# RWKV-7 chunk inverse on 32x32 array tiles, its transposed copy made by VectorE

### Which function is being tuned?

```python
def step(s, inp):
    r_t, w_t, k_t, v_t, kk_t, a_t = inp
    sa = jnp.einsum('bhvk,bhk->bhv', s, -kk_t)
    s = s * w_t[:, :, None, :] + sa[..., None] * (kk_t * a_t)[:, :, None, :] + v_t[..., None] * k_t[:, :, None, :]
    return s, jnp.einsum('bhvk,bhk->bhv', s, r_t)
s_fin, o = lax.scan(step, s0.astype(f32), (tm(r), tm(decay), tm(k), tm(v), tm(kk), tm(a)))
```

### What was edited?

T is kept in 32x32 blocks (`t_m` is 128 x 8 x 32). Four levels work on four diagonal 32x32 blocks of the array; XT is gone, and VectorE makes the transposed copy with its 32x32 transpose (`ttb`) once a level. The products of alpha and beta in the other order are gone, too, as is the mask `pair_ts`: the start matrix comes from the masked beta product by folding the two diagonal blocks together. The last level, which fills the off-diagonal block, is two products on 32x32 blocks, with all value products between them. Beta's and kappa's products now come ahead of the transposes of the keys, in other banks.

```diff
-        self.levels = 5 if prompt else 2
+        self.levels = 4 if prompt else 2
+        self.blocks = [2 * c + k for c in self.halves for k in range(2)]
...
 # GpSimd
-                    pool.wait_ge(ev["t_init"], i + 1)
+                    pool.wait_ge(ev["beta_sb"], i + 1)
                     for n in range(1, t.levels):
-                        pool.tensor_tensor(abm[n][0:T], ab[0:T], e.lv[0:T, n:n + 1, :].to_broadcast((T, H, C)), ALU.mult).then_inc(ev["abm"], 1)
+                        pool.tensor_tensor(abm[n][0:T], a_blocks[0:T], fold_lv[0:T, n:n + 1, :].to_broadcast((T, H, B)), ALU.mult).then_inc(ev["abm"], 1)
...
 # VectorE, start of the tile (the two t_m, w_z and t_t steps of before are gone)
+                        ch.after(tt(half(ab[rows], par), both(BETA_BANKS, par, rows)[:, :, 0], mb(t.strict, rows), ALU.mult))
+                    ch.wait()
+                    ch.after(dve.tensor_scalar(a_blocks[rows], ab[rows, :, 0:B], of_block[0][rows], None, ALU.mult))
+                    ch.wait()
+                    ch.after(dve.scalar_tensor_tensor(a_blocks[rows], ab[rows, :, B:C], of_block[1][rows], a_blocks[rows], ALU.mult, ALU.add))
+                    ch.wait()
+                    ch.after(tt(ttb[rows], a_blocks[rows], folded(fold_pair), ALU.mult))
+                    tt(abm[0][rows], a_blocks[rows], fold_lv[rows, 0:1, :].to_broadcast((T, H, B)), ALU.mult).then_inc(ev["abm0"], 1)
+                    ch.wait()
+                    ch.after(tt(ttb[rows], ttb[rows], folded(fold_eye), ALU.add))
+                    ch.wait()
+                    dve.transpose(tm[rows].rearrange("p h k -> p (h k)"), ttb[rows].rearrange("p h k -> p (h k)")).then_inc(ev["tm_init"], 1)
...
 # VectorE, in a level
-                            tt(tt_[rs, hs], tt_[rs, hs], q4(bank)[rs], ALU.subtract).then_inc(ev["ttn"], 1)
+                            tt(tm[rows, hs], tm[rows, hs], q4b(TXB[q])[rows], ALU.subtract).then_inc(ev["tmn"], 1)
+                        if n < t.levels - 1:
+                            dve.transpose(ttb[rows].rearrange("p h k -> p (h k)"), tm[rows].rearrange("p h k -> p (h k)")).then_inc(ev["ttn"], 1)
+                            continue
...
+                        for r in t.blocks:
+                            to, k = r ^ 2, r % 2
+                            mm = dve.transpose(tt_[B * to:B * to + B, :, B * k:B * k + B], tm[B * r:B * r + B])
...
 # TensorE
+                    def block(bank, r, col, l, x, h, to=None):
+                        o = r if to is None else to
+                        return mm_(Q[bank][B * o:B * o + B, col:col + B], l[B * r:B * r + B, h, :], x[B * r:B * r + B, h, :], **one)
...
-                    product(PAIR_BANKS, 0, C, alpha, beta, (0, 1))
-                    product(PAIR_BANKS, 4 * C, C, beta, alpha, (1, 0)).then_inc(ev["prod_mm"], 1)
+                    if t.prompt:
+                        product2(BETA_BANKS, beta).then_inc(ev["prod_mm"], 1)
+                        product2(KAPPA_BANKS, kappa).then_inc(ev["prod_mm"], 1)
...
-                                for c in t.halves:
-                                    mm = quad(XB[q], c, 1 - c, (h % 4) * C, abm[n], tm, h, **one)
+                                for r in t.blocks:
+                                    mm = block(XB[q], r, (h % 4) * B, abm[n], tm, h)
...
-                                        tx = quad(TXB[q], 1 - c, c, (h % 4) * C, tt_, xm, h, **one)
-                                    xt = quad((LAST_XTB if last and t.prompt else XTB)[q], 1 - c, 1 - c, (h % 4) * C, xm, tt_, h, **one)
+                                for r in t.blocks:
+                                    mm = block(TXB[q], r, (h % 4) * B, ttb, xb, h)
...
+                    if t.prompt:
+                        fill(f"X{n}")
+                                for c in t.halves:
+                                    mm = block(LAST_XB[q], 2 * c, (h % 4) * B, ab[:, :, B:C], tm, h, 3 - 2 * c)
+                        pe.wait_ge(ev["prod_sb"], i + 1)
+                        for h in range(H):
+                            value(h, O_BANKS, rk, (0, 1))
+                            mm = value(h, Y_BANKS, ak, (1, 0))
+                        pe.wait_ge(ev["ttn"], turned_at(t, n - 1))
+                                for c in t.halves:
+                                    mm = block(LAST_XB[q], 3 - 2 * c, (h % 4) * B, xb, tt_[:, :, B:C], h, 2 - 2 * c)
```

More of the change, by code:

```diff
@@ L150, in gpsimd @@
         for t, v in ((e.ones_bd, 1.0), (e.lv, 0.0), (e.up_strict, 1.0), (e.up_incl, 1.0),
-                     (e.pair_st, 0.0), (e.pair_ts, 0.0), (e.s_strict, 1.0), (e.s_incl, 1.0), (e.eye2, 0.0),
+                     (e.pair_st, 0.0), (e.s_strict, 1.0), (e.s_incl, 1.0), (e.eye2, 0.0),
                      (e.keep_p, 1.0), (e.keep_s, 1.0), (e.seq_of, 1.0)):
@@ L175, in gpsimd @@
             select(e.pair_st[h0:h0 + C, :].rearrange("p (q h) -> p q h", h=2)[:, :, 1], 0, [[-2, C // 2]], 1, -1.0, ALU.not_equal)
-            select(e.pair_ts[h0:h0 + C, :].rearrange("p (q h) -> p q h", h=2)[:, :, 0], -1, [[-2, C // 2]], 1, -1.0, ALU.not_equal)
         ch.wait()
@@ L1060 @@
 OUT_AT = 2 * KT
-PAIR_BANKS, BETA_BANKS, KAPPA_BANKS = (3, 5), (1, 2), (4, 0)
-XB, TXB, XTB = (1, 2), (3, 5), (4, 0)
-LAST_XTB, Y_BANKS, O_BANKS, S_BANK, TW_BANK = (1, 2), (3, 5), (4, 0), 1, 2
+BETA_BANKS, KAPPA_BANKS = (1, 2), (3, 5)
+XB, TXB = (4, 0), (1, 2)
+LAST_XB, Y_BANKS, O_BANKS, S_BANK, TW_BANK = (1, 2), (3, 5), (4, 0), 1, 2
+B = C // 2
 LORA, BONUS_BANK, SSQ_BANK, ON_BANK, V_BANK, BC_BANK, KC_BANK = (3, 5), 2, 1, 4, 0, 4, 0
@@ L1130, in phase_rwkv @@
         (ab, rb), (ak, rk) = ([x[:, :, z] for z in range(2)] for x in (by_beta, by_kappa))
-        tm, tt_, xm = (heads3(n) for n in ("t_m", "t_t", "x_m"))
-        abm_all = sb("ab_levels", [P, 5, H, C])
-        abm = [abm_all[:, n] for n in range(5)]
+        tm = sb("t_m", [P, H, B])[:, :, :]
+        tt_, xm = (heads3(n) for n in ("t_t", "x_m"))
+        xm_cols = xm.rearrange("p h k -> p (h k)")
+        xb = xm_cols[:, 0:H * B].rearrange("p (h k) -> p h k", k=B)
+        abm_all = sb("ab_levels", [P, 4, H, C])
+        part = lambda at: abm_all[:, at // 2].rearrange("p h k -> p (h k)")[:, (at % 2) * H * B:(at % 2 + 1) * H * B].rearrange("p (h k) -> p h k", k=B)
+        abm, a_blocks, ttb = [part(n) for n in range(4)], part(6), part(7)
+        fold_lv, fold_pair, fold_eye = e.lv[:, 0:4, 0:B], e.pair_st[:, 0:B], e.eye2[:, 0:B]
+        of_block = [e.eye2[:, B + k:B + k + 1] for k in range(2)]
         s_a, s_b, s_d = e.s_a[:, :, :], sb("s_b", [P, 4, HD])[:, :, :], sb("s_decayed", [P, 4, HD])[:, :, :]
@@ L1203, in phase_rwkv @@
             "raw_loaded", "pm", "shift", "tanh", "lora_mm", "gates", "sq", "ssq_mm", "floor", "root", "cs", "decay", "kf", "feat",
-            "bonus", "turned", "turned_sb", "prod_mm", "t_init", "tm_init", "prod_sb", "abm", "abm0", "x_mm", "x_sb",
+            "bonus", "turned", "turned_sb", "prod_mm", "beta_sb", "tm_init", "prod_sb", "abm", "abm0", "x_mm", "x_sb",
             "tx_mm", "tmn", "xt_mm", "ttn", "y_mm", "y_sb", "values_mm", "z0_mm", "rho_mm", "w_even", "w_odd", "w_sample", "tw_mm", "nz_sb", "s1_mm", "s_sb",
@@ L1220, in q4, with q4b @@
             return Q[q][:, cols:cols + 4 * C].rearrange("p (h t) -> p h t", h=4)
+        def q4b(q):
+            return Q[q][:, 0:4 * B].rearrange("p (h t) -> p h t", h=4)
         def half(x, par):
@@ L1228, in level_at, with turned_at @@
             return (t.i * 5 + n) * 2 + (q + 1)
+        def turned_at(t, n):
+            return t.i * 6 + n + 1
         up_banks = [fps[0], fps[1], Q[0], Q[1]]
@@ L1500, in body @@
                     for n in range(t.levels):
-                        last = t.prompt and n == t.levels - 1
-                        if not last:
-                            evacuate(f"X{n}")
+                        evacuate(f"X{n}")
                         for q in range(2):
                             act.wait_ge(ev["x_mm"], level_at(t, n, q))
-                            act.activation(xm[t.turned, 4 * q:4 * q + 4], q4(XB[q])[t.turned], ACT.Copy).then_inc(ev["x_sb"], 1)
-                        if last:
-                            evacuate(f"X{n}")
+                            act.activation(xb[0:T, 4 * q:4 * q + 4], q4b(XB[q])[0:T], ACT.Copy).then_inc(ev["x_sb"], 1)
+                    if t.prompt:
+                        for q in range(2):
+                            act.wait_ge(ev["x_mm"], level_at(t, t.levels, q))
+                            for c in t.halves:
+                                r0 = slice(C * (1 - c) + B, C * (1 - c) + C)
+                                cp = act.activation(xb[r0, 4 * q:4 * q + 4], q4b(LAST_XB[q])[r0], ACT.Copy)
+                            cp.then_inc(ev["x_sb"], 1)
+                        evacuate(f"X{t.levels}")
                     if not t.prompt:
@@ L1804, in body @@
                         dve.sem_inc(ev["ar_sb"], 1)
-                    def pairs(at, par, rows):
```

(126 more changed lines are left out.)

### What does the profiler show before the change?

One profiled execution on the slowest core, in us unless ns is written; L12 is line 12 of the kernel. 1 busy time (PEld: TensorE's weight loads), 2 busy tenths in 40 slices (PEclk: granted clock), 3 DMA queues, 4 the chain that ended last, 5 costly groups with the idle time before them and its releaser, 6 DMA issues.

```text
span 1349.9 us, 31146 instructions
## 1 busy us (share of the span) xinstructions
PE 1290.6 (96%) x13512; PEld 1179.4 (87%) x13512; DVE 783.1 (58%) x1486; ACT 440.4 (33%) x783; POOL 399.5 (30%) x406
## 2 busy tenths in 40 slices
PE   5899999999999999999999999999999989999997
PEld 4898999999988989898898989999986688898885
DVE  6386748364636647382746647383634548889222
ACT  7122122222525234252524334252524421123211
POOL 7228557372230313022121313122110043244000
PEclk8899999999999999999999999999997999999999
DMA  8241444334622213231222213231124485465211
GB/s 235 74 124 44 109 136 124 90 99 104 162 75 81 74 48 96 62 99 60 70 70 84 74 46 99 62 86 61 51 103 160 112 264 169 129 190 189 94 71 39
DMA packets 167721, 139.01 MB, mean 103 GB/s; under 512 B 34143, under 2 KB 156688, under 8 KB 167456
## 3 DMA queue, kind: packets, MB, share of 16 engines
q1 hardware_dynamic: 157314, 119.69, 30.2%
q10 hardware_dynamic: 10270, 17.32, 4.2%
HBM read 91.36 MB, written 42.34 MB: 99 GB/s over the span
## 4 chain that ended last, share of the span: by engine, by line
PE 70%; DVE 14%; ACT 5%; issue 3%; DMA 2%; ACTq 1%; POOL 1%; SPq 0%; DVEq 0%
PE f_ps L365 11%; PE f_ps L367 9%; PE f_ps L366 9%; PE q L2340 7%; PE proj_ps L365 4%; PE proj_ps L366 4%; PE proj_ps L367 4%; PE q L366 2%; PE q L367 2%; PE q L365 2%; DVE early L2053 2%; PE f_ps L2230 2%; ACT L1428 1%; PE q L2409 1%; DVE up_gu L2051 1%
## 5 line engine op out<-in xcount | busy, mean ns | idle before, releaser
L365 PE MATMUL f_ps<-h_hi,fw_hi 128*128 128x384 f32 (+1 forms) x968 | 332.7, 344 | 9.7 <-DVE ak_rk L1839 4.3
L367 PE MATMUL f_ps<-h_hi,fw_lo 128*128 128x384 f32 (+1 forms) x968 | 315.8, 326 | 0.0
L366 PE MATMUL f_ps<-h_lo,fw_hi 128*128 128x384 f32 (+1 forms) x864 | 281.4, 326 | 0.0
L1354 POOL TENSOR_TENSOR fw_lo<-fw,fw_hi 128x1024 fp32r<-128x1024 f32 x46 | 111.4, 2422 | 535.4 <-ACT fw_hi L1413 535.4
L365 PEld LDWEIGHTS f_ps<-h_hi,fw_hi 128*128 128x128 f32 x968 | 181.5, 188 | 23.8 <-issue 6.8
L367 PEld LDWEIGHTS f_ps<-h_hi,fw_lo 128*128 128x128 f32 x968 | 181.8, 188 | 0.0
L366 PEld LDWEIGHTS f_ps<-h_lo,fw_hi 128*128 128x128 f32 x864 | 162.4, 188 | 1.7 <-issue 1.7
L1428 ACT ACTIVATE f_out<-f_ps 128x384 f32<-128x384 f32 (+1 forms) x108 | 51.1, 473 | 244.8 <-PE f_ps L367 238.6
L1858 DVE TENSOR_TENSOR t_m<-t_m,q 128x256 f32<-128x256 f32 (+1 forms) x66 | 27.6, 418 | 157.5 <-PE q L2340 157.5
L365 PE MATMUL proj_ps<-h_hi,fw_hi 128*128 128x384 f32 (+1 forms) x336 | 114.4, 340 | 1.1 <-PEq L231 1.1
L366 PE MATMUL proj_ps<-h_lo,fw_hi 128*128 128x384 f32 (+1 forms) x336 | 111.2, 331 | 0.0
(11 more groups left out here) (436 smaller groups left out, 2844.0 us busy)
## 6 DMA issues: line engine op xcount, KB each, us to landing
fw<-in_w_in_dram SPq DMA_DIRECT2D x50, 512.0 KB, 4.4
projected<-f_out SPq DMA_DIRECT2D x72, 192.0 KB, 2.0
f_out<-projected SPq DMA_DIRECT2D x48, 192.0 KB, 2.7
projected<-proj_out SPq DMA_DIRECT2D x16, 544.5 KB, 4.8
raw<-projected SPq DMA_DIRECT2D x7, 838.5 KB, 6.6
projected<-f_out SPq DMA_DIRECT2D x36, 160.0 KB, 1.8
branch_z<-projected ACTq DMA_DIRECT2D x8, 544.0 KB, 5.8
xt<-in_x_prompt_dram SPq DMA_DIRECT2D x8, 512.0 KB, 5.9
```

The source lines that it names most:

```text
L365: pe.matmul(out, whi, xhi, start=first, stop=False)
L366: pe.matmul(out, whi, xlo, start=False, stop=False)
L367: return pe.matmul(out, wlo, xhi, start=False, stop=last)
L1354: pool.tensor_tensor(wlo[:, g % 2], wst[:, g % 2], whi[:, g % 2].bitcast(F32), ALU.subtract).then_inc(fw_lo, 1)
```

### How long did it take before?

| what | value |
|---|---|
| median of 3 runs | 1349.09 us (1345.49 to 1350.9) |
| the profiled execution's own time | 1351.65 us |
| its span | 1349.9 us, granted TensorE clock 0.981 |
| TensorE busy | 1290.6 us, 96% |
| VectorE / ScalarE / GpSimd busy | 783.1 (58%) / 440.4 (33%) / 399.5 us (30%) |
| the chain that ended last | TensorE 70%, VectorE 14%, ScalarE 5% |

### What was expected?

TensorE, 96% busy, was taken to bound the kernel. Certain savings of 2.6 us a tile (21 us), up to 56 us with the levels; a bit over a third of the disputed part made 33 us: 1316 us, range 1293 to 1338.

### Faster or slower?

Change in run time: -3.2%.

The kernel after the change takes 1304.92 us (median of 4 runs, 1303.47 to 1307.1) against 1347.91 us before (1345.49 to 1350.9, 4 runs). The ratio is 0.9681, 95% interval 0.9656 to 0.9707: 43 us, or 3.2%, faster. The forecast was 1316 us, with a range of 1293 to 1338.

A forecast was written before the change was run, and what follows sets the result against it.

The forecast's parts named there:

- TensorE bounds the kernel: Whole kernel: TensorE is 96% busy and in order, so the gain is its time saved per prompt tile, times eight.
- If columns bind: Four levels' products: each falls from 1.1 to 0.55 us, saving 4.4 us a tile.
- if instructions bind: Rival in the four levels: instructions can't follow faster than now, products stay 1.1 us, nothing gained; no separate chance given.
- the feared way to slower: Levels' products: 32x32 blocks don't overlap, 1.9 us each, 0.8 us more per product, about 1380 us; slower overall 0.08.
- The size of this term: Four levels' products: up to 4.4 us a tile; the forecast took a bit over a third of the disputed part.
- The pair products: TensorE, each tile: removing these 64 instructions was called a certain saving of about 1.1 us.
- The wait for the masked kappa product: TensorE's wait for ak_rk goes, since that mask is needed only late: 4.3 us over eight tiles, called certain.
- The last level: Last level with its value products: from 3.2 us to at most 2.2, a certain saving of 1.0 us a tile.
- VectorE's longer way to the first level: Before the first level: operations of about 0.4 us and a transpose added, yet start matrix expected near 607.0 to 607.8.

### Why was the prediction right, and which terms were off?

The main cause: the level products got faster because four 32x32 blocks of the array work at once and each is held for half as long. A product of 64 instructions of 32 columns takes 0.68 us, against 1.08 us for 32 instructions of 64 columns on two 64x64 quadrants and 1.09 us for 64 of them on four. That is 0.40 us for each of eight products a tile (0.47 for the first, which took 1.15 us before, its wait not counted), 3.3 us a tile, about 26 us of the 44.5 us by which the profiled span fell (1349.9 to 1305.4 us).

- **TensorE bounds the kernel, so the change is worth what it takes from TensorE.** Right. TensorE is 96% busy before and after, and 64 instructions put back into each tile of the changed kernel, for products that nobody reads, lengthened it: the tile period rose from 70.63 to 71.65 us.
- **If columns bind, a level's product falls from 1.1 to 0.55 us; if instructions bind, nothing is gained.** Columns bind, and with them the time for which an instruction holds its block. Before the change, with weights of the same 64x64, 64 instructions on four quadrants took 1.91 us for 128 columns and 1.09 us for 64, so the columns count and not the size of the weights alone (what the smaller weights of the change add, no run separates). On 64x64 quadrants half the instructions took just as long: with the transposed product taken off TensorE in four levels and VectorE transposing instead, the kernel took 1351.33 us, ratio 1.0001 (0.9985 to 1.0018). And the blocks must work together: with the level's matmuls ordered block by block, and nothing else changed, a product took 1.44 us in place of 0.68, and the kernel 1350.0 us in one run. In that order one block took an instruction of 32 columns about every 30 ns; a quadrant took one of 64 columns about every 59 ns (two at once, one instruction per 30 ns). With four blocks in turn the instructions follow by 9 ns, so the feared way to slower, blocks that do not overlap and 1380 us, did not come about.
- **The size of this term.** Mis-sized: I set the bounds at 0 and 4.4 us a tile and took a bit over a third, 1.5 us. It measured 3.3 us, three quarters. What was missing to the full 4.4 is a part of the product that does not shrink with its columns. An estimate from the two rows of before: 1.91 us for 128 columns and 1.09 us for 64 give, on a straight line, 0.68 us for 32, with 0.27 us that does not depend on the columns; halving 1.1 us halved this part, too. So rows that were there before the change held the 0.68 us that was then measured. The Trainium skill, page "TensorEngine Tiling (Array Packing)", section "Instruction Overhead", says that each matmul has about 60 cycles of overhead and warns against taking the tiling factor from a dimension that is already small. Taken alone that would have meant little gain for fewer columns; here, with f32 operands, 64 columns to 32 halved the time per block (59 to 30 ns), and the measurement decides. Section "Tiling Modes" of the same page of the Trainium skill says that different tiles can load weights and multiply in parallel; the 9 ns against 30 ns agree.
- **The pair products, 1.1 us a tile.** Right: 1.02 us when they were put back; in the two traces the stretch from the tile's first product to the first projection matmul became 1.3 us shorter (before 679.22 to 683.25, after 655.28 to 658.04). The other 0.3 us goes with the new order, beta's and kappa's products ahead of the transposes of the keys, which the forecast put at nothing; no run separates it.
- **The wait for the masked kappa product, 0.54 us a tile.** Right: it is gone after, and in the kernel before, with only the wait moved behind two projection pieces, the tile period fell by 0.61 us and the time to 1344.72 us, ratio 0.9955 (0.9933 to 0.9977).
- **The last level, 1.0 us a tile, called certain.** Wrong. I expected it to fall from 3.2 us to at most 2.2. It takes 2.34 us after and took 2.18 before. I had read 3.2 us from a tile in which TensorE paused for 0.85 us without a named reason, and taken that for the rule; the next tile shows it without the pause. Nor was there anything to gain: before, the value products ran on the quadrants that the level's products left free, and now they stand between those products and have their own 1.1 us.
- **VectorE's longer way to the first level stays hidden.** Right. The start matrix is complete 0.9 us before TensorE needs it, earlier in the tile than before (4.64 us behind TensorE's first product, before 5.30), and in the four tiles of 70.6 us from 513.80 to 796.35 the trace shows no wait of TensorE at all.
- **The sum.** Per tile 3.31 + 1.27 + 0.54 - 0.16 = 4.96 us, against a measured difference of the periods of 5.0 (75.63 to 70.63); times eight 40 us. Some 2 us more are tiles that took about 1 us over this period, four before and two after. The remaining 2.7 us lie outside the prompt tiles: 1.1 ahead of the first, where profiled runs differ by more than 4 us among themselves (the VectorE step that marks the first tile starts between 367.8 and 372.3 us), and 1.6 from the sample tile on. That the prediction of 1316 us came near is in part luck, as two errors cancel in part: the levels were too small by 1.8 us a tile, about 14 us in all, the last level too large by 1.16, about 9 us.

What stays open is why those tiles took longer. In most of them the trace shows TensorE pause for 0.6 to 0.85 us with no releaser named; the pauses come in the runs of short matmuls with no projection work between. They are not a matter of chance: in the kernel before and in its variant with one wait moved, the three pauses stand in front of the same matmuls. And in each of the four pauses before and after, one 16 KB transfer on the queue that the profile calls "instruction" (q8) starts 2.2 to 2.5 us, and ends 1.2 to 1.4 us, before TensorE goes on. This points to TensorE waiting for its next instructions, but no experiment here was aimed at it, so it is not shown.

### What carries over to other kernels?

Where small matmuls share the array, count how long each tile of the array is held and how many work at once, not how many instructions there are: work that runs on tiles which are otherwise idle is free, and taking it away gains nothing, as the kernel before without its transposed product in four levels showed (ratio 1.0001). Let neighbours in the queue use different tiles: the same 64 matmuls took 0.68 us in one order and 1.44 us in the other. To price shorter instructions, read two lengths of them: the line through 128 and 64 columns (1.91 and 1.09 us) met the 0.68 us measured at 32. And read a term's duration from more than one period of the loop before it is called certain; a pause of 0.85 us in the tile that was read cost the forecast a whole term.

### What did the runs show of the hardware that was not expected?

- Four 32x32 tiles with different rows of the array wrote into the same PSUM bank, each into its own 32 partitions, at one instruction per 9 ns; sharing a bank did not keep them from overlapping.
- Even in the order block by block, where eight instructions in a row use one block, two blocks overlapped for part of the product: 21 ns per instruction on average with 30 ns on one block.
- VectorE's transpose of 32x32 blocks over 128x256 f32 takes 0.45 us, about as much as an addition of the same size (0.42 us); split into four operations of 32x256 it takes 1.84 us in all.
